# Query heads closed one step later, key sums on VectorE, a split Fourier input, a tiled short convolution, and norm shifts on ScalarE

## What was changed

Five things are done. A query head's last product (`head_out`) is issued on VectorE behind the two rotation products of the next head, and its norm sum gets PSUM banks 6 and 7 in turn. A key head's rotation sum moves from GpSimd to VectorE, with the sine term kept in PSUM. Four or five of the nine blocks of the Fourier input (reversal on GpSimd, product on TensorE) are issued with tile 3 of the entry. The short convolution is done tile by tile. A norm's row takes its shift on ScalarE, and TensorE waits for rows one at a time where it uses them first.

```diff
-NORM_BANKS = DFT_BANKS = (6, 7)
+NORM_BANKS = DFT_BANKS = HEAD_BANKS = (6, 7)
 def entry(l, m):
     steps = [("v", l, m)] + ([("f", l, half, m) for half in range(2)] if m in tiles_of(l) else [])
-    return steps + key_heads(l)[2 * m - 2:2 * m] if m else steps
+    if m == 3:
+
+        blocks = [(l, 0, 0)] * (0 in tiles_of(l)) + [(l, 1, i) for i in range(4, 8)]
+        steps += [("backward",) + b for b in blocks] + key_heads(l)[4:6] + [("xcs",) + b for b in blocks]
+    elif m:
+        steps += key_heads(l)[2 * m - 2:2 * m]
+    return steps
...
-        blocks = [(l, g, i) for g in segs for i in range(FOLDED[g])]
-        turned = [("backward",) + b for b in blocks]
-        for step in turned[:3]:
-            yield step
-        for step in braid(braid([("xcs",) + b for b in blocks], turned[3:]), key_heads(l)[8:]):
+        blocks = [(l, 1, i) for i in range(4)]
+        for b in blocks:
+            yield ("backward",) + b
+        for step in braid([("xcs",) + b for b in blocks], key_heads(l)[8:]):
             yield step
...
-            short += [("sc", l, ci, t) for t in full]
+            for t in full:
+                short.append(("sc", l, ci, t))
+                if ci % 3 == 2 and t != 1:
+                    short.append(("sc_conv", l, ci // 3, max(t - 1, 0)))
             if ci % 3 == 2:
-                short.append(("sc_conv", l, ci // 3))
+                short.append(("sc_conv", l, ci // 3, 4))
...  TensorE
-            def project(b, key, half, t):
+            def project(b, key, half, t, norm=None):
+
                 for k in range(8):
+                    if norm:
+                        w.wait_ge(*at("h_out", *norm, t, k))
...
-                b, before = bank.claim(("head_ss", hn), ("head_out", hn))
+                if which == "q":
+                    queries.append(hn)
+                    own = HEAD_BANKS[len(queries) % 2]
+                else:
+                    own = None
+                b, before = bank.claim(("head_ss", hn), ("head_out", hn), slot=own)
...  ScalarE
+            def shift(l, which, t, p):
+
+                if which == 2:
+                    return
+                W = TILE_W[t]
...
+                for k in (2 * p, 2 * p + 1):
+                    w.wait_ge(*at("h_t", l, which, t, k))
+                    e.activation(out=hT[:, k, cols(t)], in_=tf[:, temps.slot(("norm", l, which, t, k)), 0:W],
+                                 func=AF.Identity, bias=mod_column(l, which * 3, k, int(t == 0))
+                                 ).then_inc(*tick(act_wrote, "h_out", l, which, t, k))
...  VectorE, scale
-                    w.wait_ge(*at("h_t", l, which, t, k))
-                    e.tensor_scalar(hT[:, k, cols(t)], tf[:, n, 0:W], mod_column(l, which * 3, k, s), None,
-                                    ALU.add).then_inc(*tick(dve_wrote, "h_out", l, which, t, k))
...  VectorE, turn
-                close(l, which)
-                open_head.append(hn)
+                if which == "k":
+                    close(l, which)
...
+                    if which == "k":
+                        w.wait_ge(*at("head_sin", hn))
+                        e.tensor_tensor(t1, t1, part, ALU.add).then_inc(*tick(dve_wrote, "head_sum", hn))
                 else:
                     e.tensor_copy(t1, y).then_inc(*tick(dve_wrote, "head_copy", hn))
+                if which == "q":
+                    close(l, which)
+                open_head.append(hn)
...
-            def sc_conv(l, j):
-                lo = segments(l)[0][0]
-                w.wait_ge(*at("sc_out", l, 3 * j + 2, 4))
-                for c0, n in segments(l):
-                    conv3(pbuf[:, 1, c0:c0 + n], pbuf[:, 0, c0:c0 + n], "convsc", (l * 2 + j) * 3, ("sc", l, j, c0))
...
+            def sc_conv(l, j, t):
+
+                W, c0 = TILE_W[t], TILE_C0[t]
+                left, right = int(t > 1), int(0 < t < 4)
+                key, o = (l, j, t), (l * 2 + j) * 3
+                x, c = pbuf[:, 0, :], pbuf[:, 1, cols(t)]
+                w.wait_ge(*at("sc_out", l, 3 * j + 2, t + right))
...  GpSimd
             def turn(l, which, j, t):
                 hn = (l, which, j, t)
-                W = TILE_W[t]
-                if t:
+                if t and which == "q":
...
             def backward(l, g, i):
 
-                w.wait_ge(*at("f_out", l, 1, 4))
+                w.wait_ge(*at("f_out", l, 1, (4 if i < 4 else 3) if g else 0))
```

More of the change, by code:

```diff
@@ L840, in head @@
                 project(b, key, half, t).then_inc(*tick(psum_full, "head_mm", hn))
+            queries = []
             def turn(l, which, j, t):
@@ L852, in turn @@
                     w.wait_ge(*at("head_y", hn))
-                    b, before = bank.claim(("head_rot", hn), ("head_sin", hn))
+                    b, before = bank.claim(("head_rot", hn), ("head_sin" if which == "q" else "head_sum", hn))
                     for ev in before:
@@ L861, in v @@
                 w.wait_ge(*at(*key))
-                w.wait_ge(*at(*h_written(l, 0, t)))
                 b, before = bank.claim(("v", l, t), ("v_out", l, t))
@@ L867, in v @@
                     for k in range(8):
+                        if n == 0:
+                            w.wait_ge(*at("h_out", l, 0, t, k))
                         ins = e.matmul(banks[b][:, n * 128:n * 128 + 128], hT[:, k, i * 128:i * 128 + 128],
@@ L895, in dft0 @@
                 c0 = (0, CTX)[g]
-                w.wait_ge(*at("xcs_out", l, g, FOLDED[g] - 1))
+                w.wait_ge(*at("xcs_out", l, g, 3 * g))
                 b, before = bank.claim(("dft0", l, g), ("dft0_out", l, g, 1))
@@ L1023, in gate @@
                 if i == 1:
-                    w.wait_ge(*at("sc_done", l, 1))
+                    w.wait_ge(*at("sc_done", l, 1, 4))
                 if i == 2:
@@ L1049, in up @@
                 w.wait_ge(*at(*key))
-                w.wait_ge(*at(*h_written(l, 1, t)))
                 b, before = bank.claim(("up", l, j, t, half), ("up_out", l, j, t, half))
@@ L1053, in up @@
                     w.wait_ge(*at(*ev))
-                project(b, key, half, t).then_inc(*tick(psum_full, "up_mm", l, j, t, half))
+                project(b, key, half, t, None if j or half else (l, 1)).then_inc(*tick(psum_full, "up_mm", l, j, t, half))
             def down(l, g, t, d):
@@ L1123, in norm @@
                 e.activation(out=r, in_=r, func=AF.Exp, scale=-0.5).then_inc(*tick(act_wrote, "rstd", l, which, t))
+            def shift(l, which, t, p):
+                if which == 2:
+                    return
+                W = TILE_W[t]
+                if which:
+                    w.wait_ge(*at("gate_mm", l, 7, t, 3))
+                elif l:
+                    w.wait_ge(*at("up_mm", l - 1, NFF - 1, t, 1))
+                for k in (2 * p, 2 * p + 1):
[3 more added lines that the diff above has]
+                                 ).then_inc(*tick(act_wrote, "h_out", l, which, t, k))
             def head(l, which, j, t):
@@ L1208, in sc @@
                 if ci == 4:
-                    w.wait_ge(*at("sc_done", l, 0))
+                    w.wait_ge(*at("sc_done", l, 0, t))
                 dst = big[:, 4 + ci // 3, cols(t)] if ci % 3 == 0 else pbuf[:, 1, cols(t)]
@@ L1294, in fin @@
                              func=AF.Identity).then_inc(*tick(act_wrote, "fin_out", t, k))
-            do = dict(x_in=x_in_, cond=cond, square=square_, norm=norm, head=head, turn=turn, v=v, f=f, xcs=xcs_, dft0=dft0, dft=dft, sc=sc, xp=xp_,
+            do = dict(x_in=x_in_, cond=cond, square=square_, norm=norm, scale=shift, head=head, turn=turn, v=v, f=f, xcs=xcs_, dft0=dft0, dft=dft, sc=sc, xp=xp_,
                       band=band, pm=pm, values=values, gate=gate, up=up, conv=conv, fin=fin)
@@ L1330, in scale @@
                 w.wait_ge(*at("vecs", l, which))
[L1331 to L1334, removed]
+                if l and which == 0:
                     w.wait_ge(*at("act_out", l - 1, NFF - 1, 4))
@@ L1366, in turn @@
                     e.tensor_tensor(t1, y, rope[:, 0, 0:W], ALU.mult).then_inc(*tick(dve_wrote, "head_cos", hn))
-                    _, before = head_ring(hn).claim(("head_sin", hn), ("head_sum", hn))
-                    for ev in before:
-                        w.wait_ge(*at(*ev))
+                    b = banks[bank.slot(("head_rot", hn))]
+                    if which == "k":
+                        part = b[:, 0:W]
+                    else:
+                        _, before = query_temps.claim(("head_sin", hn), ("head_sum", hn))
+                        for ev in before:
+                            w.wait_ge(*at(*ev))
+                        part = head_temp("head_sin", hn)
                     w.wait_ge(*at("head_rot", hn))
-                    b = banks[bank.slot(("head_rot", hn))]
-                    e.tensor_tensor(head_temp("head_sin", hn), b[:, 0:W], rope[:, 1, 0:W],
+                    e.tensor_tensor(part, b[:, 0:W], rope[:, 1, 0:W],
```

(29 more changed lines are left out.)

## The program it belongs to

```python
hl = modulate(rmsnorm(lat, norm1[l]), m_lat[:, 0], m_lat[:, 1])      # h * (1 + scale) + shift
zl = hl @ w_in[l]                                                    # all mixer inputs and gates
q = apply_rope(rmsnorm(z_q, q_gain), cos, sin)                       # 8 heads of 64; keys: 2 heads of 64, same steps
o_attn = softmax(q k^T / 8) v                                        # keys: latent and context
o_sc = (gb * dwconv3(gc * xs, conv_sc)) @ w_br_sc                    # short convolution, width 3 over tokens
xfour = fft2(xg, axes=(tokens, channels of a group), norm="ortho").real
o_f = xfour @ w_br_f
lat = lat + gate * ((sum of sigmoid(z_g) * branch) @ w_out)
hf = modulate(rmsnorm(lat, norm2[l]), m_lat[:, 3], m_lat[:, 4])
lat = lat + gate * ((silu(a) * b) @ w_down)                          # a, b = dwconv3(hf @ w_up)
```

## The kernel as it stood

| What | Value |
|---|---|
| Time, median of 3 runs (range) | 2962.37 us (2961.45 to 2963.68) |
| The profiled execution's own time | 2963.8 us |
| Its span on the slowest core | 2962.3 us |
| TensorE (matmul) busy | 2713.4 us, 92% |
| VectorE busy | 1737.7 us, 59% |
| ScalarE busy | 1628.1 us, 55% |
| GpSimd busy | 420.4 us, 14% |
| Chain that ended last, by engine | PE 81%, DVE 7%, issue 4%, ACT 4%, DMA 2%, POOL 2% |

### Profiler output for the unedited kernel

One profiled execution on the slowest core, in us unless ns is written; L12 is line 12 of the kernel. 1 busy time (PEld: TensorE's weight loads), 2 busy tenths in 40 slices (PEclk: granted clock), 3 DMA queues, 4 the chain that ended last, 5 costly groups with the idle time before them and its releaser, 6 DMA issues.

```text
span 2962.3 us, 44877 instructions; the slowest of 8 cores (2950.3 to 2962.3 us)
## 1 busy us (share of the span) xinstructions
PE 2713.4 (92%) x14275; PEld 1240.0 (42%) x14275; DVE 1737.7 (59%) x2717; ACT 1628.1 (55%) x2546; POOL 420.4 (14%) x469
## 2 busy tenths in 40 slices
PE   3788899999998899999998888999999988999997
PEld 2445233244544344444444452222444433444444
DVE  1525543434444789988877243334353469998874
ACT  3626799932222475555654358999212246555564
POOL 0101100033433200000000111000434320000000
PEclk7989899999999999999999999999999999999998
DMA  8321555311212131221110412000122123221102
GB/s 196 70 69 41 98 89 97 53 30 20 49 20 34 30 56 23 36 41 25 33 23 5 99 48 49 1 1 1 30 48 38 33 34 61 36 43 29 23 14 114
DMA packets 43171, 136.34 MB, mean 46 GB/s; under 512 B 4416, under 2 KB 5184, under 8 KB 41920
## 3 DMA queue, kind: packets, MB, share of 16 engines
q0 software_dynamic: 27360, 95.56, 19.6%
q1 hardware_dynamic: 15584, 37.91, 4.1%
HBM read 220.62 MB, written 8.39 MB: 77 GB/s over the span
## 4 chain that ended last, share of the span: by engine, by line
PE 81%; DVE 7%; issue 4%; ACT 4%; DMA 2%; POOL 2%; DVEq 0%; ACTq 0%; POOLq 0%; SPq 0%
PE ps L827 39%; PE ps L1002 10%; PE ps L1066 9%; PE ps L986 7%; PE ps L1030 4%; PE ps L1043 4%; DMA big<-x 1%; POOL tmp L1603 1%; PE ps L822 1%; DVE tmp L1505 1%; DVE tmp L1342 1%; PE ps L943 1%; PE ps L922 1%; ACT area L1113 1%; DVE tmp L1372 1%
## 5 line engine op out<-in xcount | busy, mean ns | idle before, releaser
L827 PE MATMUL ps<-hT,ring 128*128 128x512 bf16 (+1 forms) x6272 | 1372.6, 370 | 12.0 <-DVE latT L1489 8.8
L827 PEld LDWEIGHTS ps<-hT,ring 128*128 128x128 bf16 x6272 | 615.3, 98 | 677.4 <-issue 36.0
L1242 ACT ACTIVATE area<-ps 128x1024 bf16<-128x1024 f32 (+1 forms) x584 | 538.3, 1106 | 23.8 <-PE ps L986 16.0
L1252 ACT ACTIVATE tb<-ps 128x512 bf16<-128x512 f32 (+1 forms) x288 | 165.0, 573 | 549.2 <-PE ps L827 522.5
L1480 DVE TENSOR_TENSOR tmp<-ps,tb 128x512 f32<-128x512 f32 (+1 forms) x288 | 190.4, 662 | 400.9 <-ACT tb L1252 172.7
L1261 ACT ACTIVATE pbuf<-ps 128x512 bf16<-128x512 f32 (+1 forms) x396 | 225.1, 570 | 338.2 <-PE ps L827 337.5
L1002 PE MATMUL ps<-area 128*128 128x512 bf16 (+1 forms) x1168 | 355.3, 386 | 6.5 <-DVE big L1462 5.2
L1512 DVE SCALAR_TENSOR_TENSOR tmp<-pbuf,smalls_sb,tmp 128x512 bf16<-128x512 bf16 (+2 forms) x378 | 273.0, 722 | 39.3
L1505 DVE SCALAR_TENSOR_TENSOR tmp<-pbuf,smalls_sb,tmp 128x512 bf16<-128x512 bf16 (+2 forms) x378 | 271.1, 717 | 37.0 <-ACT tmp L1277 36.0
L1648 POOL TENSOR_TENSOR tmp<-tmp 128x512 f32<-128x512 f32 (+1 forms) x144 | 173.7, 1206 | 706.6 <-DVE tmp L1480 706.1
L1534 DVE SCALAR_TENSOR_TENSOR latT<-ps,modT,latT 128x512 f32<-128x512 f32 x320 | 224.6, 744 | 48.5 <-PE ps L1066 38.5
(11 more groups left out here) (118 smaller groups left out, 2241.0 us busy)
## 6 DMA issues: line engine op xcount, KB each, us to landing
ring<-wmod POOLq DMA_DIRECT2D x48, 512.0 KB, 5.8
ring<-win POOLq DMA_DIRECT2D x48, 512.0 KB, 9.2
ring<-wup POOLq DMA_DIRECT2D x42, 512.0 KB, 5.6
area<-rope SPq DMA_DIRECT2D x40, 256.0 KB, 2.6
big<-x SPq DMA_DIRECT2D x4, 2048.0 KB, 27.0
area<-dftl SPq DMA_DIRECT2D x32, 256.0 KB, 2.6
area<-wdn POOLq DMA_DIRECT2D x8, 1024.0 KB, 12.7
out<-hT SPq DMA_DIRECT2D x4, 2048.0 KB, 7.0
```

Of the source, the lines that this page charges most:

```text
L827: ins = e.matmul(banks[b][:, 0:TILE_W[t]], weight_cols(key, half)[:, k, :], hT[:, k, cols(t)], start=k == 0, stop=k == 7)
L1242: e.activation(out=prob((l, pi))[:, :, 0:W], in_=ps[:, b:b + 2, 0:W], func=AF.Exp, scale=0.125).then_inc(*tick(act_wrote, "exp", l, pi))
```

## On the chip

The kernel now needs 1.2% less time.

The changed kernel takes 2925.96 us against 2962.37 us, each the median of three runs, a ratio of 0.9877 with an interval from 0.9863 to 0.9892. That is 36 us faster, in the forecast direction, where 61 us were forecast. A run in which one die's cores had a lower clock than the other's is left out of these and all later times, which leaves of one kernel (the queries put back) a single time, without a ratio, and in its trace cores 0 to 3; with one such run of each kernel counted in, the medians of four are 2926.88 and 2963.02 us. The forecast range ended at 2926 us, so 2926.88 us lies just above it and 2925.96 us at its very edge. Either way only 36 of the forecast 61 us came.

What follows compares the result with a forecast made beforehand. TensorE was busy 92% of the span, so gain lay only where it starves. Terms of 24, 16, 12 and 9 us sum to 61: 2962 - 61 is about 2901 us, 8 times in 10 between 2876 and 2926 us.

Steps and rivals of the forecast that it cites:

- forecast of 24 us: Query heads: hiding GpSimd's sum leaves ScalarE binding; some 13 us go in layer 1, 11 us in layer 0.
- Key sums and Fourier input: Fourier input and keys: half the reversed blocks go earlier, a key chain loses about 0.7 us per head; 12 us gained.
- Norm rows: Last tile's norm rows: every 0.75 us with ScalarE's shift, taken singly by TensorE; 16 us gained, including smaller feed-forward entry waits.
- strongest way to a slower kernel: ScalarE waits for VectorE's rows; a third of 91 us on the path, other gains 10 us: 2982 us; slower 0.03.
- Short convolution: TensorE's one 9.7 us wait for a Fourier output behind the long convolution on VectorE; by tiles, 9 us go.

## Afterwards

### Why the prediction was right in direction and wrong in size

**The main cause.** Most of the gain is the query heads. Before, each head's last product on VectorE stood ahead of the next head's rotation and waited for GpSimd's sum, so a head took 3.47 us. With it behind the rotation the sum is hidden, and a head takes 2.56 us. The two query stages went from 61.8 to 47.9 and from 53.9 to 42.0 us, and the start of layer 1's attention gave 3.2 us more. With only this part put back, the stages were again 61.8 and 54.0 us, and TensorE's last instruction came 26.2 us later in the trace, out of the 37.5 us that lie there between before and after. This part has two halves, the later place of the product and PSUM banks 6 and 7 for the norm sum, which were put back together, so their shares are not known. The forecast of 24 us for it, from ScalarE's idle time, was close, and its mechanism was right: the sum is hidden and ScalarE's wait for the rotation, 11.6 us before, is gone. It did not see that VectorE would then be as full as ScalarE (2.54 us of work per head each), as its first rotation product grew from 0.68 to 1.19 us beside GpSimd's sum.

**Key sums and Fourier input: size near, mechanism half wrong.** The forecast was 12 us for both, most of it from issuing half the reversed blocks earlier. The key sums did it alone: with them back on GpSimd the kernel took 2936.35 us, against 2925.96 for the changed kernel (the median of three runs), and TensorE's last instruction came 10.9 us later. On GpSimd the sum took 1.26 us in the last head's chain and also held back the reversals. The early blocks gave nothing and cost 3.0 us at TensorE's last instruction: with the Fourier input in one part, and the key sums still on VectorE, the kernel took 2923.26 us, and TensorE waited for no reversal even then. With the sums on GpSimd and half the blocks early, 7.8 of the 12.7 us of waits for reversals remained. So the step that failed was to lay these waits to the late blocks and not to the key sums that stood ahead of them on GpSimd.

**Norm rows: the step that failed most.** The forecast was 16 us, from rows every 0.75 us, with the shift on ScalarE, and products that start with the first row. In the last tile of layer 1's feed-forward entry the rows came every 0.84 us instead of 1.25, and TensorE's direct wait for them fell from 13.2 to 1.8 us. But that wait was not what the time was made of. In the feed-forward entries the next stage is paced by VectorE's convolution, and took the gain back: from the gates to the last down product layer 1 went from 856.5 to 854.6 us. With TensorE waiting for all eight rows again the kernel ended only 3.2 us later in the trace. And in layer 0's entry the shifts on ScalarE cost more than that. Squares are made there, in order, on ScalarE, which was 35.3 us of 50 busy and became 42.3. With the shifts alone back on VectorE the kernel took 2917.98 us, 8 us less than the changed one, and the time to layer 0's first Fourier product fell from 150.5 to 143.5 us. So the term of +16 was about -3 (3.2 for the single rows, less 6.1 for the shifts, both at TensorE's last instruction in the traces, if the two add up). The forecast had named ScalarE's queue as the strongest way to a slower kernel, with 30 us lost; the loss was real, at 6 to 8 us, but the sum put it at nothing.

**Short convolution: half seen.** The forecast was 9 us, from one wait of 9.7 us in layer 0. That layer gave 5.4 us, and layer 1, where TensorE had waited 1.1 us, lost 5.4: the Fourier outputs there stand behind a run of tiles' convolutions in VectorE's order. The wait there grew to 4.4 us, and behind it the granted clock of TensorE was 0.50 for some 4 us, so that sixteen products took 5.40 us instead of 3.45; the two together are nearly all of the 5.4 us. With the convolution whole again the stages were 6.0 us longer and 5.7 us shorter, and the kernel took 2927.24 us, the same within its interval. The step that failed was to read the trace only where the wait stood, and not where the new order would put one.

**The sum.** In the traces, one profiled run of each kernel, the parts, each taken alone out of the changed kernel, are worth at TensorE's last instruction 26.2 (queries), 10.9 (key sums), 3.2 (single rows), 1.6 (convolution), -3.0 (early Fourier blocks) and -6.1 us (shifts on ScalarE), 32.8 in all. Repeated runs of one kernel differ by 1 to 3 us in the median span of their cores, so the 1.6 us can't be told from nothing and the terms of 3 us hardly. Before and after differ by 37.5 us; the 4.7 us between them belong to no part taken alone. Some 4 us of it lie in layer 1's entry, which is 8.6 us shorter, while there the key sums give 6.4, the single rows 0.7 and the early blocks -2.6 us; which parts give it only together is open.

### What to carry to other kernels

When one engine's in-order queue waits for a slow helper once per item, issue that item's last step behind the next item's first ones; the new period can be read off as the busiest engine's work per item, timed with the helper running beside it (here 2.54 us of work, 2.56 us per head). Before moving an operation off an engine, look at both engines' busy time in the very stretch where it runs, not over the span, and at what queues behind it. A wait that the profile shows at a stage's start is worth its length only if the next stage is not held by another engine; and a long operation cut in pieces can move a wait to a stage that had none.

### What the runs showed of the hardware

VectorE's cosine product, the first of the two rotation products, which reads two operands from SBUF, took 0.684 us in the query heads of layer 1 before and 1.19 us in most after. The timeline of the kernel after, core 0 (start us, us, engine, line):

```profile
1732.27 0.67 DVE L1428 TENSOR_TENSOR big<-tmp,ps 128x512 bf16<-128x512 f32 x1
...
1732.49 1.26 POOL L1643 TENSOR_TENSOR tmp<-tmp 128x512 f32<-128x512 f32 x1 [1.29 <-DVE tmp L1404]
...
1733.11 1.19 DVE L1393 TENSOR_TENSOR tmp<-area 128x512 f32<-128x512 bf16 x1 [0.17 <-DVE big L1428]
...
1734.23 0.68 DVE L1404 TENSOR_TENSOR tmp<-ps,area 128x512 f32<-128x512 f32 x1
```

It starts 0.64 us before GpSimd's sum ends and finishes 0.55 us after that end. The products that read one operand from PSUM (L1428, L1404) keep their 0.67 to 0.68 us, also beside GpSimd's sum. The Trainium skill, page "SBUF — State Buffer", section "SBUF: two separate sides", says that GpSimd and a VectorE operation with two SBUF inputs take a shared port pair as an exclusive lock, and that the other blocks. The trace agrees. In both layers' query heads the product ended about 0.55 us after the sum, however much of the sum was left when it started: with 0.29, 0.46, 0.64 and 1.17 us left it took 0.84, 1.01, 1.19 and 1.71 us. The one time that the product started first, at 1722.78 us, it kept its 0.68 us and GpSimd's sum took 1.57 us instead of 1.26. So the hidden sum is not free: VectorE's three operations per head now add up to 1.19 + 0.68 + 0.67 = 2.54 us, about as much as ScalarE's four, 0.60 + 0.69 + 0.67 + 0.58 = 2.54 us, and the two are equally near to holding the 2.56 us period.

In layer 1 TensorE's granted clock fell behind the 4.4 us wait for a Fourier output in the kernel after, and not behind the 1.1 us wait in the kernel before. After, core 0, TensorE was busy 2.3 of the 6 us up to 1662 us, and the clock from 1662 to 1666 us was 0.50, the 1.2 GHz level. Before, core 6, the clock from 1684 to 1696 us stayed at 1.00, the 2.4 GHz level.
